# Third fp32 chunk, moved modulations, a moved bank and condition rows by way of DRAM in a two-block diffusion layer

## The chip, the cores and the metric

The kernel runs on one core of a Trainium2 chip. The metric is the device time of one execution in microseconds; three executions were timed, and one further execution was taken by the hardware profiler. Engines: PE multiplies matrices, ACT does activations, casts and copies, DVE does elementwise work, SP issues most of the DMAs. ACT issues some DMAs of its own on a second queue.

## The reference, cut to what matters

Two transformer blocks run one behind the other on one sequence `x` of 256 tokens and a context `ctx` of 256 tokens, both of width 1024, all in fp32. A condition vector for the first block and two more (for x and for ctx) for the second give shift, scale and gate of every sublayer.

```python
# block 1
mod = silu(c) @ w_ada + b_ada                       # six vectors of 1024
h = modulate(rms_norm(x, g_mix), sh_m, sc_m)
proj = h @ w_in                                     # q, k, v of two attentions, and gate logits
oa = moba_attention(qa, ka, va, rel_bias)           # softmax with a relative-position bias
ob = stick_breaking_attention(qb, kb, vb)
x = x + gt_m * ((sigmoid(g_a) * (oa @ w_br_moba) + sigmoid(g_b) * (ob @ w_br_sb)) @ w_out)
u = causal_depthwise_conv(modulate(rms_norm(x, g_ffn), sh_f, sc_f) @ w_up)
x = rms_norm(x + gt_f * ((gelu(u_gate) * u_val) @ w_down), g_final)
# block 2: an even layer (x and ctx: gated convolution and Fourier mixing), then an odd one
# (convolution, and window attention with the keys and values of ctx), each modulated by
# silu(cvec) @ w_mod + b_mod; a last rms_norm gives the output
```

## The kernel before

**Layout.** Activations are held with features on the 128 partitions: `xs` is `[128, 8 tiles, 512]`, in each tile 256 columns of x and then 256 of ctx. While block 1's first norm runs, the ctx half of `xs` holds the normalised x in fp32 (`h_first`). `proj` and the arrays of the stages share `arena`.

**Weights.** All weights come as 1 MB pieces of 128 x 2048, in the order of the list `ORDER` (`stream_order`, line 69): "lin" pieces are chunks of weight matrices, "mod" pieces the matrices of the modulations. SP loads them into four slots (`raw`) and issues a piece only when the piece that had its slot four earlier is done with (line 330). A lin chunk is cut in two on its way: ACT casts the high half `w_hi` (L390), DVE subtracts for the low half `w_lo` (L902), and PE makes three passes of it, high by high, high by low, low by high (`triple`, L1471): 48 matmuls of 256 columns for one half of the tokens. Three slots (`SPL`) hold such halves. In the FFN, PE also waits for DVE's work on `arena` (L1116). A mod piece never goes to PE: DVE multiplies it with the condition vector and adds up in one instruction (L869, two per piece for one condition vector, four where x and ctx have one each).

**Head.** Chunks 0 and 1 (`AS_LOADED`) aren't split: `load_as_it_is` brings them to `arena` and `first_chunks` (L1558) multiplies them in fp32 while x is still being normalised tile by tile. Ahead of that PE spreads the first condition row to all partitions by K=1 matmuls (`spread`, L1535), works on zeros (L1542), sums the squares of x (L1506), spreads two more condition rows by four such matmuls (L1535), and makes the table of bias rows (L1550). Chunk 2 is the first that is split, in two halves; PE starts on it when the first half of its low part is there.

**Projection and gate stage.** Chunks 0 to 11 give `proj`, taken out of PSUM by ACT (`take_out`, L467) from `bank[j % 2]`. In the gate stage the eight gate chunks 12 to 19 run between the pieces of both attentions, one pair of heads `p` in two of its eight steps `h`; from the second on, a pair opens with the values of the pair before it (L1656), and its scores follow (L1605, L1610). The bias of each head is a 128 x 256 tile (`trev`, three buffers) that ACT's queue loads from the DRAM scratch `diff` (`load_trev`, L444) and PE adds by L1610. Heads 0 to 2 are loaded during the projection, 3 and 4 at h = 0, 5 and 6 at h = 2, 7 at h = 4. ACT's queue also loads the ctx half of `xs` (L492).

**Later stages.** Branch and output chunks are 20 to 27, the FFN's 28 to 60, then the even layer's (LIN_EIN = 61 on), the odd layer's inputs (LIN_OIN = 76 to 88) and outputs (89 to 92). In the window loop (eight steps `p` of one input chunk each) PE computes the scores of p (L1970), a chunk, the transposes of p-1 (L1982) and the values of p-2 (L1994); DVE in step p takes maxima, then splits the chunk two steps ahead with the mods in front of it, then normalises the weights of p. In `xs_d` each partition's eight tiles lie 2 KB apart, so a load of one half moves runs of 1 KB.

## Time and profile before

| | us |
|---|---|
| three timed runs | 777.11, 778.62, 779.36 |
| their median | 778.62 |
| the profiled execution | 784.57 |
| its span, first to last instruction | 782.8 |
| PE busy in it | 760.3 (97%) |
| DVE busy | 643.3 (82%) |
| ACT busy | 386.4 (49%) |

The span is one execution; every duration below belongs to it. The profiled execution took 5.95 us more than the median of the timed ones. PE is busy nearly throughout, so the places of interest are the few at which it stands still and those at which its granted clock is under 1.00.

### The profile page before, as it was taken

The page shows a single profiled execution, that of the slowest core. Times are in us where ns is not written, and L with a number is a line of the kernel's source. Part 1 is how long each engine was busy: PE and PEld are TensorE (multiplying, and loading weights), DVE is VectorE, ACT ScalarE, POOL GpSimd, SP SyncE. Part 2 cuts the span into 40 slices and gives each one's busy share as a digit, 9 for nine tenths or more (in the row PEclk, how much of TensorE's full clock was granted, in tenths as well). Part 3 has the DMA queues.
Part 4 walks back from the last instruction along what each step waited for, and adds up shares of the span by engine and source line. Part 5 has one row for each costly group of instructions (what it writes and reads, how often), then busy time and mean ns, then how long its engine had stood idle before and what let it go on. Part 6 is the DMA issues. An engine that isn't in the chain of part 4 may idle for free.

```text
span 782.8 us, 13021 instructions
## 1 busy us (share of the span) xinstructions
PE 760.3 (97%) x5414; PEld 696.0 (89%) x5414; DVE 643.3 (82%) x1030; ACT 386.4 (49%) x530; POOL 1.3 (0%) x10
## 2 busy tenths in 40 slices
PE   8999997999999999999999999999999999899996
PEld 3699986999999999999999998888777899899995
DVE  5887784995897898999988769999989977976753
ACT  4544454557447545554537532321464355445752
POOL 0000000000000000000000000000000000000000
PEclk9899998999999999999999999999999999999998
DMA  9999995765563567656656251212105542854101
GB/s 356 418 392 385 359 384 208 254 228 194 190 254 128 208 224 264 260 221 238 248 214 216 81 187 56 97 66 107 55 0 214 213 149 95 321 179 144 58 2 54
DMA packets 25927, 154.94 MB, mean 198 GB/s; under 512 B 2660, under 2 KB 7309, under 8 KB 7821
## 3 DMA queue, kind: packets, MB, share of 16 engines
q1 hardware_dynamic: 22940, 150.37, 51.9%
q10 hardware_dynamic: 2930, 3.76, 1.5%
q8 instruction: 42, 0.69, 0.3%
q14 instruction: 15, 0.12, 0.0%
HBM read 153.06 MB, written 1.06 MB: 197 GB/s over the span
## 4 chain that ended last, share of the span: by engine, by line
PE 84%; DVE 7%; DMA 5%; ACT 2%; issue 1%; SPq 1%; DVEq 0%; ACTq 0%
PE psum L1471 70%; DMA consts<-diff 3%; DMA raw<-in_w 2%; DVE w_lo L902 2%; DVE w_lo L869 2%; PE psum L1506 1%; PE psum L1558 1%; PE psum L1806 1%; PE psum L1994 1%; PE psum L1970 1%; PE psum L1982 1%; PE psum L1792 1%; PE psum L1656 1%; DVE att L936 1%; PE psum L1641 1%
## 5 line engine op out<-in xcount | busy, mean ns | idle before, releaser
L1471 PE MATMUL psum<-h_hi,w_hi 128*128 128x256 f32 (+1 forms) x1296 | 392.1, 303 | 2.0 <-DVE arena L1116 0.8
L1471 PE MATMUL psum<-h_lo,w_hi 128*128 128x256 f32 (+1 forms) x1296 | 387.5, 299 | 0.0
L1471 PE MATMUL psum<-h_hi,w_lo 128*128 128x256 f32 (+1 forms) x1296 | 387.4, 299 | 0.0
L1471 PEld LDWEIGHTS psum<-h_hi,w_hi 128*128 128x128 f32 x1296 | 248.2, 192 | 12.9 <-issue 2.6
L1471 PEld LDWEIGHTS psum<-h_lo,w_hi 128*128 128x128 f32 x1296 | 248.4, 192 | 8.1 <-issue 0.5
L1471 PEld LDWEIGHTS psum<-h_hi,w_lo 128*128 128x128 f32 x1296 | 248.2, 192 | 7.5
L902 DVE TENSOR_TENSOR w_lo<-raw,w_hi 128x2048 fp32r<-128x2048 f32 x90 | 206.0, 2289 | 28.3 <-ACT w_hi L390 27.4
L390 ACT CAST w_hi<-raw 128x2048 fp32r<-128x2048 f32 x90 | 171.5, 1907 | 44.5 <-DMA raw<-in_w 39.8
L869 DVE SCALAR_TENSOR_TENSOR w_lo<-raw,cond 128x1024 fp32r<-128x1024 f32 x88 | 104.2, 1221 | 8.3 <-PE psum L1471 7.5
L869 DVE SCALAR_TENSOR_TENSOR w_lo<-raw,arena 128x1024 fp32r<-128x1024 f32 x48 | 56.8, 1220 | 8.7 <-ACT arena L440 6.9
L595 ACT ACTIVATE arena<-psum,vec 128x256 f32<-128x256 f32 x44 | 22.5, 566 | 58.6 <-DVE g_lo L1132 54.3
L1194 DVE SCALAR_TENSOR_TENSOR arena<-att,vec,arena 128x256 f32<-128x256 f32 x116 | 47.0, 480 | 0.1
L1471 PE MATMUL psum<-g_hi,w_hi 128*128 128x256 f32 x160 | 45.5, 285 | 0.0
L1471 PE MATMUL psum<-g_lo,w_hi 128*128 128x256 f32 x160 | 45.3, 283 | 0.0
L1471 PE MATMUL psum<-g_hi,w_lo 128*128 128x256 f32 x160 | 45.3, 283 | 0.0
L407 ACT ACTIVATE att<-xs 128x256 f32<-128x256 f32 x32 | 12.4, 412 | 44.3 <-DVE xs L1301 24.0
L1471 PEld LDWEIGHTS psum<-g_hi,w_hi 128*128 128x128 f32 x160 | 30.7, 192 | 0.1
L1471 PEld LDWEIGHTS psum<-g_lo,w_hi 128*128 128x128 f32 x160 | 30.7, 192 | 0.0
L1471 PEld LDWEIGHTS psum<-g_hi,w_lo 128*128 128x128 f32 x160 | 30.7, 192 | 0.0
L1111 DVE SCALAR_TENSOR_TENSOR arena<-psum,vec,arena 128x255 f32<-128x255 f32 x44 | 19.2, 477 | 10.7 <-ACT arena L595 10.7
L424 ACT ACTIVATE h_hi<-att,modv 128x256 fp32r<-128x256 f32 x48 | 22.6, 504 | 8.4 <-DVE att L936 8.4
L1194 DVE SCALAR_TENSOR_TENSOR att<-arena,att 128x256 f32<-128x256 f32 x56 | 22.5, 480 | 0.0
(234 smaller groups left out, 764.4 us busy)
## 6 DMA issues: line engine op xcount, KB each, us to landing
raw<-in_w SPq DMA_DIRECT2D x139, 1024.0 KB, 4.9
arena<-in_w SPq DMA_DIRECT2D x2, 1024.0 KB, 12.0
xs<-in_xs SPq DMA_DIRECT2D x1, 1024.0 KB, 10.0
consts<-diff ACTq DMA_DIRECT2D x8, 128.0 KB, 8.7
xs<-in_xs ACTq DMA_DIRECT2D x1, 1024.0 KB, 21.8
out<-xs SPq DMA_DIRECT2D x2, 384.0 KB, 2.8
consts<-in_c ACTq DMA_DIRECT2D x1, 512.0 KB, 3.5
arena<-in_c ACTq DMA_DIRECT2D x1, 448.0 KB, 3.2
```

What stands on the lines that cost most here:

```text
L390: nc.scalar.copy(w_hi[:, slot, :], raw[:, rslot, :]).then_inc(sem("hi_done"), 1)
L407: nc.scalar.activation(square_tmp(name)[:, k, :], xs[:, k, s * T:(s + 1) * T], ACT.Square).then_inc(sem(f"sq_{name}"), 1)
L424: nc.scalar.activation(h_hi[:, k, s * T:(s + 1) * T], norm_tmp[:, k, :], ACT.Identity, bias=shift_col(sh, k, v), scale=1.0).then_inc(sem(" ...
L595: nc.scalar.activation(dst[:, t, :], (src or bank[which])[:, t * T:(t + 1) * T], ACT.Identity, bias=col("b_conv", tile), scale=col("w_conv ...
L869: last = nc.vector.scalar_tensor_tensor(w_lo[:, slot, D * t:D * (t + 1)], raw[:, rslot, D * t:D * (t + 1)], 1.0, c, ALU.mult, ALU.mult, ac ...
L902: nc.vector.tensor_tensor(w_lo[:, slot, :], raw[:, rslot, :], w_hi[:, slot, :].bitcast(F32), ALU.subtract).then_inc(sem("lo_done"), 1)
L936: nc.vector.scalar_tensor_tensor(norm_tmp[:, k, :], xs[:, k, s * T:(s + 1) * T], coef[:, at + k:at + k + 1], rstd_of, ALU.mult, ALU.mult). ...
L1111: me.mark(nc.vector.scalar_tensor_tensor(dst[:, t, 1:T], src[:, t * T:(t + 1) * T - 1], col("w_conv", 44 + tile), dst[:, t, 1:T], ALU.mult ...
L1194: nc.vector.scalar_tensor_tensor(out, src, weight, acc, ALU.mult, ALU.add).then_inc(sem("conv_tap"), 1)
L1471: last = mm(out, w[a], x[b], start=start and n == 0, stop=stop and n == 2, skip_group_check=skip)
L1506: last = mm(bank[2 + s][:, s * T:(s + 1) * T], ones, square_tmp(name)[:, k, :], start=(k == 0), stop=(k == KT - 1))
L1558: last = mm(halves(bank[j])[m], w_first[:, j, a:a + P], h_first[:, k, :], start=(k == 0 and m == 0), stop=(k == KT - 1), skip_group_check= ...
```

## The change

- **Head.** `AS_LOADED` is 3: chunk 2 too is loaded as it is and multiplied in fp32, on `bank[2]`; the orders of `first_chunks` and of `ORDER` follow, and chunk 3 is the first that is split, in one piece. The four K=1 matmuls that spread two condition rows become 18 matmuls on zeros.
- **Condition rows.** The two rows are loaded to one partition, put through silu, stored in `diff` behind the bias rows, and read back from there to all 128 partitions at h = 0 of the gate stage (1 MB on ACT's queue, behind heads 3 and 4). DVE waits for it at h = 4.
- **ctx.** Its load moves from the front of the gate stage to h = 4.
- **Moved bank.** Chunk 11 of the projection goes to `wide[:, 3]`; the gate stage waits for 11 evacuations, and for the twelfth at h = 1.
- **Moved mods.** One goes from the FFN to the even layer's chunk LIN_EIN + 2; four go from in front of LIN_OIN + 4 to + 7 to in front of LIN_OIN + 7 to + 10.
- **Layout.** `xs` is `[128, 2, 8, 256]`, in DRAM too; each half is one run of 8 KB per partition, for the loads and the stores.

On PE, in the head, L1535 spreads condition rows (`arena`, one row), L1542 works on zeros, L1506 sums squares, L1550 makes bias rows, L1558 is the fp32 chunks and L1471 the first split one. Before:

```order
L1535 MATMUL psum<-arena 128x512 x2
L1542 MATMUL psum<-zeros 128x512 x14
L1506 MATMUL psum<-att,c 128x256 x8
L1535 MATMUL psum<-arena 128x512 x4
L1550 MATMUL psum<-arena,rel 8x384
L1558 MATMUL psum<-xs,arena 128x256 x32
L1471 MATMUL psum<-h_hi,w_hi 128x256
```

After:

```order
L1545 MATMUL psum<-arena 128x512 x2
L1552 MATMUL psum<-zeros 128x512 x14
L1516 MATMUL psum<-att,c 128x256 x8
L1557 MATMUL psum<-zeros 128x512 x18
L1560 MATMUL psum<-arena,rel 8x384
L1568 MATMUL psum<-xs,arena 128x256 x48
L1481 MATMUL psum<-h_hi,w_hi 128x256
```

Eighteen matmuls on zeros stand where four spreads stood, and sixteen more fp32 matmuls stand ahead of the first split chunk.

On ACT at the start of the gate stage, L467 takes out chunk 11, the DMA rows are its queue's (`xs<-in_xs` is ctx, `consts<-diff` are bias tiles), and L500 is the softmax of a pair. Before:

```order
L390 CAST w_hi<-raw 128x2048
L467 ACTIVATE arena<-psum 128x512
L492 DMA xs<-in_xs 128x8x256
L444 DMA consts<-diff 128x256 x2
L500 ACTIVATE att,small<-psum,small 128x128
L500 ACTIVATE att,small<-psum,small 128x256
```

After:

```order
L400 CAST w_hi<-raw 128x2048
L477 ACTIVATE arena<-psum 128x512
L457 DMA consts<-diff 128x256 x2
L551 DMA cond<-diff 128x2048
L511 ACTIVATE att,small<-psum,small 128x128
L511 ACTIVATE att,small<-psum,small 128x256
```

The bias tiles no longer stand behind ctx; the condition rows stand behind the bias tiles.

On DVE at the entry of the window loop, L869 is a mod, L902 a low half, L1365 to L1372 the maxima of a step. Before:

```order
L1356 TENSOR_TENSOR arena<-arena 128x256
L869 SCALAR_TENSOR_TENSOR w_lo,modv<-raw,cond 128x1024 x2
L902 TENSOR_TENSOR w_lo<-raw,w_hi 128x2048
L869 SCALAR_TENSOR_TENSOR w_lo,modv<-raw,cond 128x1024 x2
L902 TENSOR_TENSOR w_lo<-raw,w_hi 128x2048
L1365 TENSOR_REDUCE small<-psum 128x1 x2
L1368 SCALAR_TENSOR_TENSOR small<-small 128x2
L1372 TENSOR_TENSOR small<-small,vec 128x2
L869 SCALAR_TENSOR_TENSOR w_lo,modv<-raw,cond 128x1024 x2
L902 TENSOR_TENSOR w_lo<-raw,w_hi 128x2048
```

After:

```order
L1366 TENSOR_TENSOR arena<-arena 128x256
L917 TENSOR_TENSOR w_lo<-raw,w_hi 128x2048 x2
L1375 TENSOR_REDUCE small<-psum 128x1 x2
L1378 SCALAR_TENSOR_TENSOR small<-small 128x2
L1382 TENSOR_TENSOR small<-small,vec 128x2
L917 TENSOR_TENSOR w_lo<-raw,w_hi 128x2048
```

The mods that stood in front of the first three low halves are gone from there and come in the steps p = 1 to 4.

The diff, cut to its core (the renaming of `xs[:, k, s * T:(s + 1) * T]` to `xs[:, s, k, :]` is left out):

```diff
-AS_LOADED = 2
+AS_LOADED = 3
...
-        n = int(j >= 2) if j < LIN_GATE else 0 if j == LIN_GATE else ...
+        n = 1 + (j == AS_LOADED) if j < LIN_GATE else 0 if j == LIN_GATE else ...
...
-        n = int(j in [ffn_down(c) for c in range(1, FF_STEPS - 3)] + [ffn_up(0) + 1, ffn_up(10) + 1])
+        n = int(j in [ffn_down(c) for c in range(1, FF_STEPS - 3)] + [ffn_up(0) + 1])
...
-        n = 2 if j == LIN_EOUT + 4 else int(j == LIN_EIN + 3 or LIN_EOUT < j < LIN_EOUT + 4 or LIN_OIN + 4 <= j < LIN_OIN + 8)
+        n = 2 if j == LIN_EOUT + 4 else int(j in (LIN_EIN + 2, LIN_EIN + 3) or LIN_EOUT < j < LIN_EOUT + 4 or LIN_OIN + 7 <= j < LIN_OIN + 11)
...
+        def first_bank(j):
+            return bank[2] if j == 2 else bank[j % 2]
+        def proj_bank(j):
+            return wide[:, 3, :] if j == LIN_GATE - 1 else first_bank(j)
...
-                    sp.dma_start(xs[:, :, 0:T], xs_d[:, :, 0:T]).then_inc(sem("x_loaded"), 16)
+                    sp.dma_start(xs[:, 0, :, :].rearrange("p k n -> p (k n)"), xs_d[:, 0, :]).then_inc(sem("x_loaded"), 16)
...
+                elif r == 6:
+                    load_as_it_is(1)
                 elif r == 7:
-                    load_as_it_is(1)
+                    load_as_it_is(2)
...
+            act.dma_start(cond[0:1, :, :], bass.AP(cond_d.tensor, D, [[0, 1], [D, 2], [1, D]])).then_inc(sem("cond_rows"), 16)
...
-            nc.scalar.activation(cond_row[:, D:3 * D], cond_row[:, D:3 * D], ACT.Silu).then_inc(sem("cond_row_ready"), 1)
+            nc.scalar.activation(cond[0:1, :, :], cond[0:1, :, :], ACT.Silu).then_inc(sem("cond_rows_silu"), 1)
+            act.wait_ge(sem("cond_rows_silu"), 1)
+            act.dma_start(bass.AP(diff_d.tensor, 3072, [[0, 1], [D, 2], [1, D]]), cond[0:1, :, :]).then_inc(sem("cond_stored"), 16)
...
-            for v in range(2):
-                act.wait_ge(sem("cond_spread"), 4 + 2 * v)
-                nc.scalar.copy(cond[:, v, :], wide[:, 2 * v:2 * v + 2, :].rearrange("p b n -> p (b n)")
-                               ).then_inc(sem("cond_ready"), 1)
...
-            act.dma_start(xs[:, :, T:2 * T], xs_d[:, :, T:2 * T]).then_inc(sem("ctx_loaded"), 16)
+            act.wait_ge(sem("cond_stored"), 16)
...
+                if h == 0:
+                    act.dma_start(cond[:, :, :], bass.AP(diff_d.tensor, 3072, [[0, P], [D, 2], [1, D]])).then_inc(sem("cond_ready"), 16)
+                if h == 4:
+                    act.dma_start(xs[:, 1, :, :].rearrange("p k n -> p (k n)"), xs_d[:, 1, :]).then_inc(sem("ctx_loaded"), 16)
...
-            pe.wait_ge(sem("cond_row_ready"), 1)
-            for n in range(2, 6):
-                spread(n)
+            pe.wait_ge(sem("cond_ada_ready"), 2)
+            for n in range(18):
+                mm(bank[1], zeros[:, 0:P], zeros[:, :], start=True, stop=True)
...
-            first_chunks(0, range(6))
+            first_chunks(0, range(4))
             pe.wait_ge(sem("first_loaded1"), 16)
-            first_chunks(1, range(6))
-            first_chunks(0, (6, 7))
-            first_chunks(1, (6, 7))
+            first_chunks(1, range(4))
+            first_chunks(0, (4, 5))
+            first_chunks(1, (4, 5))
+            pe.wait_ge(sem("first_loaded2"), 16)
+            first_chunks(2, range(6))
+            for j in range(AS_LOADED):
+                first_chunks(j, (6, 7))
...
-            pe.wait_ge(sem("proj_evac"), 12)
+            pe.wait_ge(sem("proj_evac"), LIN_GATE - 1)
...
+                    if h == 1:
+                        pe.wait_ge(sem("proj_evac"), LIN_GATE)
```

## Rows read from the trace of the kernel before

**Rows 1.** Waits of PE, longest first: engine, output, line, releaser; total us, times, longest

```profile
PE psum L1610 <- DMA consts<-diff: 5.8, 1, 5.8
...
PE psum L1471 <- DVE arena L1116: 0.8, 1, 0.8
...
PE psum L1605 <- ACT arena L467: 0.7, 1, 0.7
```

**Rows 2.** Timeline of PE, 17 to 46 us: start, duration, engine, line, operation

```profile
16.93 3.98 PE L1535 MATMUL psum<-arena 1*128 1x512 f32 x8
...
22.29 6.05 PE L1558 MATMUL psum<-xs,arena 128*128 128x256 f32 x16
29.10 10.71 PE L1558 MATMUL psum<-xs,arena 128*128 128x256 f32 x48 [0.76 <-ACT xs L431]
```

**Rows 3.** Stretches: length, busy us per engine (count), granted clock, DMA share, GB/s

```profile
21.00:25.00 4.00, 4.00 (x8) 2.18 (x7) 4.00 (x10) 4.00 (x9) 0.00 (x0) 0.50 1.01 420
118.00:124.00 6.00, 1.49 (x5) 1.31 (x6) 0.00 (x0) 0.00 (x0) 0.00 (x0) 0.60 0.67 248
680.00:690.00 10.00, 10.00 (x76) 9.46 (x75) 9.24 (x20) 5.93 (x10) 0.00 (x0) 0.88 0.81 297
687.80:696.80 9.00, 9.00 (x83) 8.28 (x82) 6.48 (x12) 5.94 (x12) 0.00 (x0) 1.00 0.75 284
696.80:705.80 9.00, 9.00 (x84) 8.27 (x82) 5.05 (x10) 4.42 (x9) 0.00 (x0) 1.00 0.35 117
```

**Rows 4.** Timeline of PE, 107 to 109 us: bf16 columns at full clock

```profile
107.97 0.40 PE L1625 MATMUL psum<-mask 128*128 128x128 bf16 x4
108.18 0.36 PE L1471 MATMUL psum<-h_hi,w_hi 128*128 128x256 f32 x1
```

**Rows 5.** Timeline of SP's queue, 0 to 18 us: start and duration of issue

```profile
1.66 1.86 SPq L339 DMA_DIRECT2D xs<-in_xs  x1
...
10.97 0.43 SPq L335 DMA_DIRECT2D arena<-in_w  x1
```

**Rows 6.** Timeline of DVE, 30 to 50 us: the low half of chunk 4

```profile
48.69 2.29 DVE L902 TENSOR_TENSOR w_lo<-raw,w_hi 128x2048 fp32r<-128x2048 f32 x1 [1.06 <-ACT w_hi L390]
```

**Rows 7.** Timeline of ACT and its queue, 96 to 145 us

```profile
97.70 0.63 ACTq L492 DMA_DIRECT2D xs<-in_xs  x1
100.81 0.82 ACTq L444 DMA_DIRECT2D consts<-diff  x2
```

**Rows 8.** DMA issues of the page: KB each, median us from issue to landing

```profile
xs<-in_xs SPq DMA_DIRECT2D x1, 1024.0 KB, 10.0
consts<-diff ACTq DMA_DIRECT2D x8, 128.0 KB, 8.7
xs<-in_xs ACTq DMA_DIRECT2D x1, 1024.0 KB, 21.8
```

**Rows 9.** Timeline of PE, 110 to 165 us: openings of pairs (L1656)

```profile
114.10 0.87 PE L1656 MATMUL psum<-att,arena 128*64 128x256 f32 x8
...
141.01 0.87 PE L1656 MATMUL psum<-att,arena 128*64 128x256 f32 x8
...
160.12 0.87 PE L1656 MATMUL psum<-att,arena 128*64 128x256 f32 x8
```

**Rows 10.** Timeline of DVE, 440 to 470 us: the pause ahead of modulation 38

```profile
454.74 1.23 DVE L869 SCALAR_TENSOR_TENSOR w_lo<-raw,cond 128x1024 fp32r<-128x1024 f32 x1 [7.50 <-PE psum L1471]
```

**Rows 11.** Timeline of ACT, 673 to 677 us: a cast waiting for weights

```profile
675.08 1.90 ACT L390 CAST w_hi<-raw 128x2048 fp32r<-128x2048 f32 x1 [5.51 <-DMA raw<-in_w]
```

**Rows 12.** Timeline of PE, 676 to 700 us: steps of the window loop

```profile
678.38 1.52 PE L1970 MATMUL psum<-arena 64*128 64x256 f32 x8 [2.34 <-ACT att L811]
...
687.84 1.13 PE L1970 MATMUL psum<-arena 64*128 64x256 f32 x8
...
695.80 1.09 PE L1994 MATMUL psum<-consts,arena 128*64 128x128 f32 x16
696.83 1.14 PE L1970 MATMUL psum<-arena 64*128 64x256 f32 x8
```

More of the change, by code:

```diff
@@ L71, in stream_order @@
     m = MOD_FIRST
-    for j in range(2, LIN_BR + 3):
+    for j in range(AS_LOADED, LIN_BR + 3):
         order += [("lin", j)]
-        n = int(j >= 2) if j < LIN_GATE else 0 if j == LIN_GATE else 2 if j in (LIN_GATE + 2, LIN_GATE + 4) else int(j <= LIN_BR)
+        n = 1 + (j == AS_LOADED) if j < LIN_GATE else 0 if j == LIN_GATE else 2 if j in (LIN_GATE + 2, LIN_GATE + 4) else int(j <= LIN_BR)
         order += [("mod", m + k) for k in range(n)]
@@ L167, in build @@
         cond_ada = gate[:, 3072:4096]
-        cond_row, ones_row = arena[0:1, 0:3 * D], arena[0:1, 3 * D:3 * D + P]
+        cond_row, ones_row = arena[0:1, 0:D], arena[0:1, D:D + P]
         onehot = gate[0:33, 2048:2432]
@@ L451, in _ @@
                 square("mix", k)
+            load_ln_exp()
             rstd_of("mix")
@@ L461, in _ @@
             first_tiles((6, 7))
-            split(2)
+            split(AS_LOADED)
+            shift_hi("mix", (6, 7))
             def take_out(j):
                 act.wait_ge(sem("lin_done"), LIN_OPEN + j + 1)
-                nc.scalar.activation(proj[:, j, :], bank[j % 2][:, :], ACT.Copy,
+                nc.scalar.activation(proj[:, j, :], proj_bank(j), ACT.Copy,
                                      scale=QK if j % 6 < 2 else 1.0).then_inc(sem("proj_evac"), 1)
-            take_out(0)
-            shift_hi("mix", (6, 7))
+            for j in range(AS_LOADED):
+                take_out(j)
+            split(AS_LOADED + 1)
             act.dma_start(consts[:, 0:512], c1_d[:, 0:512]).then_inc(sem("c1_loaded"), 16)
-            for j in range(1, LIN_GATE):
+            for j in range(AS_LOADED, LIN_GATE):
                 split(j + 2)
@@ L990, in _ @@
             first_scaled(3, 4, "coef_ready", 1)
-            rslot = RAW_OF_LIN[AS_LOADED] % RAW
-            for n, (hi, lo) in enumerate((("first_hi_half", "first_lo_half"), ("hi_done", "lo_done"))):
-                part = slice(D * n, D * (n + 1))
-                dve.wait_ge(sem(hi), 1)
-                nc.vector.tensor_tensor(w_lo[:, AS_LOADED, part], raw[:, rslot, part], w_hi[:, AS_LOADED, part].bitcast(F32),
-                                        ALU.subtract).then_inc(sem(lo), 1)
+            split(AS_LOADED)
             first_lo(3, 4)
-            for j in range(1, LIN_GATE):
+            for j in range(AS_LOADED - 1, LIN_GATE):
                 split(j + 2)
@@ L1557, in first_chunks @@
                         a = 256 * k + P * m
-                        last = mm(halves(bank[j])[m], w_first[:, j, a:a + P], h_first[:, k, :],
+                        last = mm(halves(first_bank(j))[m], w_first(j)[:, a:a + P], h_first[:, k, :],
                                   start=(k == 0 and m == 0), stop=(k == KT - 1), skip_group_check=True)
@@ L1563, in _ @@
             pe.wait_ge(sem("first_loaded0"), 16)
-            first_chunks(0, range(6))
+            first_chunks(0, range(4))
             pe.wait_ge(sem("first_loaded1"), 16)
-            first_chunks(1, range(6))
-            first_chunks(0, (6, 7))
-            first_chunks(1, (6, 7))
-            pe.wait_ge(sem("proj_evac"), 1)
-            for m in range(2):
-                for k in range(KT):
-                    if m == 0 and k == 0:
-                        pe.wait_ge(sem("first_lo_half"), 1)
-                    if m == 0 and k == 4:
-                        pe.wait_ge(sem("lo_done"), 1)
-                    if m == 0:
-                        tile_ready("mix")(k)
-                    last = triple(halves(bank[0])[m], whl(AS_LOADED, 256 * k + P * m, P), hhl(k, 0, T), k == 0, k == KT - 1)
-            last.then_inc(sem("lin_done"), 1)
-            for j in range(AS_LOADED + 1, LIN_GATE):
+            first_chunks(1, range(4))
[3 more added lines that the diff above has]
+            first_chunks(2, range(6))
+            for j in range(AS_LOADED):
+                first_chunks(j, (6, 7))
+            for j in range(AS_LOADED, LIN_GATE):
                 pe.wait_ge(sem("proj_evac"), j - 1)
                 if j % 6 < 4:
-                    features(j, j % SPL, halves(bank[j % 2]), 0, T)
+                    features(j, j % SPL, halves(bank[j % 2]), 0, T, ready=tile_ready("mix") if j == AS_LOADED else None)
                 else:
-                    tokens(j, j % SPL, halves(bank[j % 2]), 0)
+                    tokens(j, j % SPL, halves(proj_bank(j)), 0)
             def q_of(h, branch, a, b):
@@ L2193 @@
     aps = [nc.dram_tensor("in_" + k, v.shape, F32, kind="ExternalInput").ap() for k, v in arrays.items()]
-    diff = nc.dram_tensor("diff", (8, 384), F32).ap()
-    out = nc.dram_tensor("out", (P, KT, T), F32, kind="ExternalOutput").ap()
+    diff = nc.dram_tensor("diff", (5120,), F32).ap()
+    out = nc.dram_tensor("out", (P, KT * T), F32, kind="ExternalOutput").ap()
     build(nc, *aps, diff, out)
     r = run(nc, [{"in_" + k: v for k, v in arrays.items()}], core_ids=[0])
-    return r.results[0]["out"].transpose(2, 1, 0).reshape(1, T, D)
+    return r.results[0]["out"].reshape(P, KT, T).transpose(2, 1, 0).reshape(1, T, D)
```

62 lines of the change are left out of this document (30 added, 32 removed).

## The prediction

> **What bounds the kernel now.** PE is busy for 760.3 of the span's 782.8 us (both in the table), so time is to be had where PE stands still, and where its granted clock is under 1.00. I read PE's waits first: of those whose place the change touches there are three, 5.8 us for a bias tile, 0.8 us in the FFN, 0.7 us for an evacuation ahead of the gate stage [rows 1]. A fourth, 2.34 us, stands at the second step of the window loop [rows 12]. Next I read stretches with the granted clock: it was 0.50 at 21 to 25 us, behind matmuls with one row of weights; 0.60 in a stretch that holds the first of these waits, and 0.88 just behind the last [rows 3]. A clock of 0.50 is the lower of the two levels, 1.2 of 2.4 GHz. So a wait costs more than its own length, and I price each by two like periods of PE, one with the wait and one without. Last I followed each wait back through the engine that PE waited for.
>
> **The gate stage: -7.8.** PE opens pair 1 at 114.10, stands for 5.83 us on `consts<-diff`, and opens pair 2 at 141.01 and pair 3 at 160.12 [rows 1, 9]. The two periods hold the same work: 26.91 and 19.11, so the wait with its aftermath costs 7.80. The tile was issued at 100.81, behind the ctx load issued at 97.70 on the same queue [rows 7]. ctx landed 21.8 us after its issue, so at 119.5, while the median bias tile took 8.7 [rows 8]. With ctx gone from there, tile 3 lands by about 109.5 and is needed by about 114 to 116: the wait goes. What is late next? Tiles 5 and 6 are issued behind the 1 MB of condition rows. The trace has no read of one DRAM row by all partitions. Its bounds are a 1 MB load, 10.0 on SP's queue and 21.8 on ACT's, and eight times a tile of an eighth of the size, 69.6 [rows 8]. I take 21.8, the same size on the same queue in the same stage: issued at about 100, landed at 122. Tile 5 is needed at about 133 (pair 2 opens at 141.01 - 7.8 - 2.1, and 1.7 us later it needs its tiles), and DVE wants the rows at h = 4, at about 131. That leaves some 9 us, and ctx, now at h = 4, is first read hundreds of microseconds later. Cost of the detour: nothing, covered by those 9 us.
>
> The trace shows a tile kept back for as long as the load ahead of it on its queue. The Trainium skill ("DMA: Bandwidth & Descriptors", section "Issuing engines are not separate DMA queues") says that transfers of all issuing engines run on the same 16 DMA engines and interleave. By that rule alone, 1 MB of condition rows in the place of 1 MB of ctx would load the engines as before and the wait would stay; that is rival C. The row that speaks against it: the DMA share was 0.67 in the very stretch of the wait, so the engines had room and the tile still wasn't there [rows 3].
>
> **The moved bank: -0.7.** PE waits 0.7 us for the take-out of chunk 11 [rows 1]. On a bank of its own, chunk 11 is needed as `proj` only at h = 1, one gate chunk later; ACT takes it out in between, with nothing of PE's behind it.
>
> **Mod 37: -0.8.** The 0.8 us in the FFN is PE waiting for DVE on `arena` [rows 1]; the mod in front of that chunk is four instructions of 1.22, and moved away it takes 4.9 us from DVE there, more than the wait. In its new place DVE sits idle for 7.50 us ahead of the next mod [rows 10], so 4.9 more are covered. Were that cover gone, up to 4.9 would show.
>
> **The window loop: -3.8.** The second step waits 2.34 us for ACT's exponentials [rows 12]. ACT's cast ahead of them waited 5.51 us for weights [rows 11], whose slot was freed late since DVE did a mod of 2.4 us ahead of each low half. The step with the wait's aftermath takes 687.84 - 678.38 = 9.46. The next takes 696.83 - 687.84 = 8.99 and has the values (L1994) in it for the first time, 696.83 - 695.80 = 1.03, which the step before hasn't. So the aftermath is 9.46 - (8.99 - 1.03) = 1.50, and the term 2.34 + 1.50 = 3.84. The mods go to steps 1 to 4, where a step is 9.0 us and DVE is busy for 6.48 (step 2) or 5.05 (step 3) [rows 3]: with 2.4 more, 8.9 and 7.5. Step 2 is tight, but the low half split there is for a chunk two steps on, and the weights that DVE normalises behind it are read by PE a whole chunk later. So I count nothing there; rival D counts it.
>
> **The head: -1.4, between -2.5 and +1.3.** What ends the head is the low half of chunk 4, which DVE starts at 48.69 and ends at 50.98, behind a cast that waited for its weights [rows 6]; the DMA engines are full all through (share 1.01) [rows 3]. Up to this piece the old order loads x, 8 mods, 2 fp32 chunks, lin 2, 3, 4 and mods 8, 9; the new one x, 8 mods, 3 fp32 chunks, lin 3, 4 and mods 8, 9: as many megabytes, so the split of chunk 4 starts no later, and no earlier but for x itself. The issue of x took SP 1.86 us against 0.43 for a weight chunk [rows 5], the one row that shows what runs of 1 KB cost; all pieces behind it come up to 1.4 earlier. I take that whole difference as the term. PE has to keep up. Before, four spreads took 16.93 to 20.9, and the clock was 0.50 behind them: the first 16 fp32 records took 6.05 us and the next 48 took 10.71, 0.22 each [rows 2]; 32 matmuls leave these 64 records, so a matmul leaves two. At full clock the first 16 would have taken 3.5, 2.5 less. Now 18 matmuls on zeros stand there. Four of 128 bf16 columns take 0.21 [rows 4], so one of 512 takes 0.21 at full clock, and 18 take 3.8: PE comes out of them at 20.7, as before out of the spreads. Three fp32 chunks are 48 matmuls, 96 records, 21.4 us at full clock; with the bias rows and a pause or two for tiles PE is at chunk 3 at about 43.5. A split chunk takes some 5.8 (a window step of 8.99 less scores, transposes and values of about 1.05 each [rows 12]), so chunk 3 ends at 49.3, and chunk 4's low half at 50.98 - 1.4 = 49.6: the loads decide, by little. If the zeros run at half clock they take 7.6, and everything behind is late by 3.8 less the 2.5: +1.3. If the pieces come earlier still and PE keeps the whole 2.5, -2.5. No row shows x in runs of 8 KB; between the two ends I stay with the row on its issue.
>
> The Trainium skill ("DMA: Bandwidth & Descriptors", section "Specifications") puts the least transfer for line rate at 512 B, so runs of 1 KB would already run at full rate and x would gain nothing. By that rule the head's term would be about 0: rival B.
>
> **The sum.** -7.8 - 0.7 - 0.8 - 3.8 - 1.4 = -14.5 on the profiled execution, 784.57 to 770.1. The median of the runs is 5.95 less than that execution; the waits are the same work in both, so I take the sum off the median: 778.62 - 14.5 = 764.1. The stores at the end, in longer runs, I count at nothing: the three of them move under 1 MB with nothing of PE's behind.
>
> **Rivals.** (B) The head gives nothing or loses: term 0 to +1.3, so 765.5 to 766.8. For it: PE's records in the projection stand edge to edge, so any delay of a low half shows, and no row shows the new loads. Against it: the 0.50 clock, whose cause is removed. (C) The bias tile stays late, at pair 1 or, behind the condition rows, at pair 2: 764.1 + 7.8 = 771.9. Against it: the tile now stands ahead of the 1 MB. (D) The mods cost in the window loop what they cost ahead of it: step 2 runs full, its maxima come late, PE waits for the exponentials; the gain of 3.8 halves or goes: 766.0 to 767.9. For it: 8.9 of 9.0; against it: the two-step lead. (E) Slower: the condition rows take so long from one DRAM row that tile 5 and DVE's wait at h = 4 hold PE. DVE's queue then holds the low halves of the gate chunks, for which PE waits next. It decides from a landing about 27 us after issue; to be slower by 2.3 us it must cost 16.8, so land after some 44 us. At the bound of 69.6 it would cost 42.6: 806.7. For it: tiles of an eighth need 8.7; against it: much of these 8.7 is the queue's fullness, not size.
>
> **How the numbers follow.** Forecast 0.62 (763.0 to 765.4: the head's term from -2.5 to just under B's), B 0.18, D 0.10, C 0.05, E 0.04, more gained than the ends allow 0.01. Forecast, B and D hold 0.90; they reach from 763.0 to 767.9, and with half the runs' spread, 1.1, at each end the range is 761.9 to 769.0. A measurement of this kernel can tell about 0.3%, 2.3 us, from no change. All cases but E lie below 776.3: faster 0.96; E gives slower 0.03 and same 0.01.
>
> **What would show it.** In the trace of after: no wait of L1610 for `consts<-diff`, and pairs 1 and 2 both near 19.1 apart; no wait for chunk 11's evacuation; no wait for `arena` in the FFN; steps of the window loop at 8.0 and 9.0 without a wait for ACT; a granted clock near 1.00 from 17 to 29 us, chunk 4 at about 49.8. The prediction is wrong if a wait appears at DVE's h = 4, if the zeros show a clock of 0.50, or if the projection's chunks stand further apart than before.

## The result, and the profile after

The changed kernel took 770.95 us (median of 7 executions, 770.74 to 771.58), the kernel before 777.11 beside it (7 executions, 775.26 to 782.6): a ratio of 0.9913, 95% interval 0.9885 to 0.9941, some 6.2 us less. The forecast was 764.1, in a range of 761.9 to 769.0: the direction was right, the gain less than half of the 14.5 us forecast, the time 1.95 us above the range.

The profiled execution of the changed kernel took 770.95 too, its span was 768.8 us. Read against the first profile of before, 784.57, the fall is 13.6 us, nearly the sum of the prediction. So on that execution, which wasn't like the others, the sum came out to within 0.9 us. The waits of PE in the profile after (engine, output, line, releaser; total us, times, longest):

```profile
PE psum L1545 <- DMA arena<-in_cond: 2.3, 1, 2.3
PE psum L1568 <- DMA arena<-in_w: 2.0, 1, 2.0
PE psum L1481 <- DVE w_lo L917: 1.3, 1, 1.3
```

The waits of [rows 1] for the bias tile, for DVE's `arena` and for chunk 11's evacuation are gone; two in the head are new, 2.0 us for the first fp32 weights and 1.3 us for a low half. The openings of pairs 1 and 2 of the gate stage (timeline of PE: start, duration), against [rows 9]:

```profile
113.39 0.87 PE L1659 MATMUL psum<-att,arena 128*64 128x256 f32 x8
...
132.49 0.87 PE L1659 MATMUL psum<-att,arena 128*64 128x256 f32 x8
```

The period is 132.49 - 113.39 = 19.10, as forecast, against 26.91. The first four steps of the window loop, against [rows 12], of which the second had the wait:

```profile
659.27 1.13 PE L1975 MATMUL psum<-arena 64*128 64x256 f32 x8
...
666.36 1.13 PE L1975 MATMUL psum<-arena 64*128 64x256 f32 x8
...
674.33 1.13 PE L1975 MATMUL psum<-arena 64*128 64x256 f32 x8
...
683.32 1.13 PE L1975 MATMUL psum<-arena 64*128 64x256 f32 x8
```

They stand 7.09, 7.97 and 8.99 apart; no wait, no aftermath. The head on PE (zeros, fp32 chunks, first matmul of chunk 4), against [rows 2]:

```profile
14.95 4.05 PE L1557 MATMUL psum<-zeros 128*128 128x512 bf16 x18
...
21.71 22.62 PE L1568 MATMUL psum<-xs,arena 128*128 128x256 f32 x96 [1.97 <-DMA arena<-in_w]
...
51.39 0.36 PE L1481 MATMUL psum<-w_hi,h_hi 128*128 128x256 f32 x1 [1.31 <-DVE w_lo L917]
```

The zeros took 4.05, PE came out of them at 19.0 instead of 20.9, and then waited 1.97 us for weights; chunk 4 began at 51.39 with a wait of 1.31, where it began at 51.31 before without one. The granted clock was 1.00 in the zeros (15 to 19 us) and again from 25 to 29, but behind the wait for weights it fell once more, to 0.57 where it was 0.50 before [rows 3]:

```profile
21.00:25.00 4.00, 3.29 (x9) 2.71 (x10) 4.00 (x9) 1.98 (x5) 0.00 (x0) 0.57 1.02 424
```

The prediction wanted it near 1.00 from 17 to 29. The DMA issues of ACT's queue, against [rows 8]:

```profile
consts<-diff ACTq DMA_DIRECT2D x8, 128.0 KB, 6.8
cond<-diff ACTq DMA_DIRECT2D x1, 1024.0 KB, 10.5
xs<-in_xs ACTq DMA_DIRECT2D x1, 1024.0 KB, 8.2
```

The condition rows landed in 10.5 us, at the low end of the bounds taken; rival E was far off.

### The profile page after: what moved, and what is told of

The parts are those of the page before. It is cut to its first block, busy times and chain, and to the rows that moved or that the text cites. A ratio compares the mean times of both kernels' runs of the same rounds, so it can differ in the third digit from the quotient of the medians.

```text
span 768.8 us, 13004 instructions
## 1 busy us (share of the span) xinstructions
PE 755.4 (98%) x5408; PEld 693.2 (90%) x5408; DVE 641.6 (83%) x1028; ACT 382.7 (50%) x526; POOL 1.3 (0%) x10
## 4 chain that ended last, share of the span: by engine, by line
PE 91%; DMA 4%; DVE 3%; ACT 1%; issue 0%; SPq 0%; DVEq 0%
PE psum L1481 78%; DMA raw<-in_w 4%; PE psum L1516 2%; DVE w_lo L884 1%; PE psum L1811 1%; PE psum L1975 1%; PE psum L1999 1%; PE psum L1987 1%; PE psum L1797 1%; PE psum L1659 1%; PE psum L1644 0%; PE psum L1614 0%; PE psum L1779 0%; PE psum L1776 0%; PE psum L1860 0%; PE psum L1844 0%
## 5 line engine op out<-in xcount | busy, mean ns | idle before, releaser
L1481 PE MATMUL psum<-h_hi,w_hi 128*128 128x256 f32 (+1 forms) x1280 | 386.9, 302 | 1.1 <-DVE h_lo L1277 0.5
L1481 PE MATMUL psum<-h_hi,w_lo 128*128 128x256 f32 (+1 forms) x1280 | 382.5, 299 | 0.0
L1481 PE MATMUL psum<-h_lo,w_hi 128*128 128x256 f32 (+1 forms) x1280 | 382.5, 299 | 0.0
L1481 PEld LDWEIGHTS psum<-h_hi,w_hi 128*128 128x128 f32 x1280 | 244.6, 191 | 11.7 <-issue 2.6
L1481 PEld LDWEIGHTS psum<-h_lo,w_hi 128*128 128x128 f32 x1280 | 244.8, 191 | 8.0 <-issue 0.5
L1481 PEld LDWEIGHTS psum<-h_hi,w_lo 128*128 128x128 f32 x1280 | 244.7, 191 | 7.6
L1481 PE MATMUL psum<-g_lo,w_hi 128*128 128x256 f32 x160 | 45.3, 283 | 0.0
L1481 PE MATMUL psum<-g_hi,w_lo 128*128 128x256 f32 x160 | 45.3, 283 | 0.0
L1568 PE MATMUL psum<-xs,arena 128*128 128x256 f32 x96 | 22.6, 400 | 2.0 <-DMA arena<-in_w 2.0
## 6 DMA issues: line engine op xcount, KB each, us to landing
cond<-diff ACTq DMA_DIRECT2D x1, 1024.0 KB, 10.5
```

The source lines that it names most:

```text
L1481: last = mm(out, w[a], x[b], start=start and n == 0, stop=stop and n == 2, skip_group_check=skip)
L1568: last = mm(halves(first_bank(j))[m], w_first(j)[:, a:a + P], h_first[:, k, :], start=(k == 0 and m == 0), stop=(k == KT - 1), skip_group_ ...
```

## The experiments

Three theories came first. **Theory 1**: the wait for the bias tile in the first profile was peculiar to that execution, and the other timed ones hardly had it; then the lost gain is the gate stage's term. **Theory 2**: it was the window loop's wait that varied. **Theory 3**: neither, the loss is one that no wait shows. For the head a second set asked why nothing came of it.

### The kernel before once more

No edit.

> The kernel before, unchanged, to see another execution of it in a profile beside many timed ones. Theory 1 (the bias tile's wait varies): the 5.8 us that PE waited for the bias tile belong to the one execution profiled first; here the wait is under 2 us, the second window step still waits 2.3 us, and the span is near 775. Theory 2 (the window loop's wait varies): the tile's wait is again 5 to 6 us, the window step's is gone. Theory 3 (neither): both waits are there in full, the span is near 782, and timed runs are shorter for a reason that no wait shows.

776.85 us (12 executions, 775.16 to 782.7), beside 776.85 (23) of the kernel before. The profiled one took 776.87, span 775.1. Openings of pairs 1 and 2, and the first three window steps, on PE:

```profile
114.22 0.87 PE L1656 MATMUL psum<-att,arena 128*64 128x256 f32 x8
...
133.32 0.87 PE L1656 MATMUL psum<-att,arena 128*64 128x256 f32 x8
...
661.10 1.13 PE L1970 MATMUL psum<-arena 64*128 64x256 f32 x8
...
670.68 1.13 PE L1970 MATMUL psum<-arena 64*128 64x256 f32 x8 [2.42 <-ACT att L811]
...
680.13 1.13 PE L1970 MATMUL psum<-arena 64*128 64x256 f32 x8
```

No wait at the tile: 133.32 - 114.22 = 19.10, the period of the changed kernel. The window step's wait is there, 2.42. That is Theory 1. The two profiles of before differ by 784.57 - 776.87 = 7.70 in time, and by as much, 141.01 - 133.32 = 7.69, at the opening of pair 2, where pair 1 opens within 0.12. ctx landed in (issues of the page: KB, us to landing)

```profile
xs<-in_xs ACTq DMA_DIRECT2D x1, 1024.0 KB, 14.1
```

14.1 us instead of 21.8 [rows 8]. The tile that pair 1 needs was issued at 100.93 and landed 12.9 us later, at 113.8 (in the first profile 21.6 later, at 122.4); PE took it at 116.64. It was in time by 2.8 us.

### ctx moved alone

```diff
-            act.dma_start(xs[:, :, T:2 * T], xs_d[:, :, T:2 * T]).then_inc(sem("ctx_loaded"), 16)
...
+                if h == 4:
+                    act.dma_start(xs[:, :, T:2 * T], xs_d[:, :, T:2 * T]).then_inc(sem("ctx_loaded"), 16)
```

> The kernel before, with only the ctx load moved from the front of the gate stage to h = 4, behind the bias tiles. Theory 1: the wait for the tile is gone in the profile, but the median falls by under 2 us, since ordinary executions hardly had it. Theory 2 and theory 3: the median falls by the whole period difference, 7.8 us, to about 769.

776.67 us (12 executions, 774.96 to 779.12), ratio to before 0.9994 (0.9981 to 1.0006). So in the middle of the executions the step on which more than half of the forecast gain rested gave nothing. Theories 2 and 3 fall, and Theory 1's bound of 2 us holds. The profiled one took 775.11, and its trace has one more thing to tell: the second window step waits as ever,

```profile
670.41 1.13 PE L1970 MATMUL psum<-arena 64*128 64x256 f32 x8 [2.41 <-ACT att L811]
```

but the clock behind the wait (stretches; the last three numbers are granted clock, DMA share, GB/s) stayed up,

```profile
670.00:680.00 10.00, 9.59 (x80) 8.67 (x81) 9.76 (x18) 5.85 (x13) 0.00 (x0) 1.00 0.77 279
```

where in the profile of `before_again`, 776.87, it fell behind the same wait:

```profile
670.00:680.00 10.00, 9.32 (x66) 8.91 (x66) 9.79 (x17) 4.36 (x10) 0.00 (x0) 0.83 0.75 277
```

So the aftermath, 1.50 us in the prediction, is itself there in one execution and absent in another.

### The odd layer's modulations moved alone

```diff
-LIN_OIN + 4 <= j < LIN_OIN + 8
+LIN_OIN + 7 <= j < LIN_OIN + 11
```

> The kernel before, with only the four modulations of the odd layer's inputs moved three chunks later. Theory 1: the median falls by 3.8 us (2.34 of wait and 1.50 of aftermath). Theory 2: it falls by under 1 us. Theory 3: it falls by something between.

773.0 us (5 executions, 772.7 to 773.71) against 776.85: -3.85, the term of the window loop to a tenth, and a spread of 1.0 us where ctx moved alone left 4.2. No wait was left at the second step.

### Both moved

The two diffs above together.

> The kernel before with the ctx load at h = 4 and the four modulations late. Theory 1a (the executions of 775 to 779 differ by what follows the window step's wait, and the tile only makes the rare ones above 780): all within 1 us, 772.5 to 773.1, as with the modulations alone. Theory 1b (the spread of 775 to 779 comes from ctx and the tile): the spread is narrower than with the modulations alone and the median lower by 0.5 us or more.

772.91 us (5, 772.51 to 773.05): the same as with the modulations alone. Theory 1a holds; ctx early in the gate stage costs the usual execution nothing.

### ctx put back in the changed kernel

```diff
+            act.dma_start(xs[:, 1, :, :].rearrange("p k n -> p (k n)"), xs_d[:, 1, :]).then_inc(sem("ctx_loaded"), 16)
...
-                if h == 4:
-                    act.dma_start(xs[:, 1, :, :].rearrange("p k n -> p (k n)"), xs_d[:, 1, :]).then_inc(sem("ctx_loaded"), 16)
```

> The changed kernel, with only the ctx load put back to the front of the gate stage, now in runs of 8 KB and with the condition rows behind the tiles. Theory 1: the median rises by 0 to 2 us. Theory 2 and theory 3: it rises by up to 7.8 us.

770.71 us (5, 770.43 to 770.8), no more than with ctx late. In runs of 8 KB ctx landed in 9.1 us.

### ctx and the condition rows ahead of the tile

As the last, and the load of the condition rows moved with ctx.

> The changed kernel, with ctx and the condition rows, 2 MB, both on ACT's queue ahead of bias tiles 3 and 4, to have the tile late in every execution. Theory 1 (the wait for the tile is real when the tile is late, and costs its length and an aftermath of the clock): tile 3 lands at 120 to 126, PE waits 4 to 10 us at pair 1 and the time rises by 1 to 1.4 times the wait, 775 to 784. Rival (the first profiled execution lost its 7.8 us to something else that only came together with the wait): no wait or no rise.

770.69 us (5, 770.49 to 771.48), no wait. My price for the place on the queue was wrong here: 2 MB ahead of the tile still let it land in time. The two loads:

```profile
xs<-in_xs ACTq DMA_DIRECT2D x1, 1024.0 KB, 9.1
cond<-diff ACTq DMA_DIRECT2D x1, 1024.0 KB, 13.7
```

### ctx back, in runs of 1 KB

`ctx_early`, and in DRAM x and ctx side by side in each tile again (the load of x changes with it):

```diff
-    xs = np.stack([z.T.reshape(8, P, T).transpose(1, 0, 2).reshape(P, KT * T) for z in (x, cx)], 1)
+    xs = np.ascontiguousarray(np.concatenate([x.T.reshape(8, P, T), cx.T.reshape(8, P, T)], 2).transpose(1, 0, 2))
...
-            act.dma_start(xs[:, 1, :, :].rearrange("p k n -> p (k n)"), xs_d[:, 1, :])
+            act.dma_start(xs[:, 1, :, :], xs_d[:, :, T:2 * T])
```

> The changed kernel with ctx in front of the gate stage and x and ctx in runs of 1 KB, as before the change. Theory L (it is the short runs that make ctx, and the tile behind it, slow in some executions): ctx lands 11 to 22 us after its issue against 9.1 in runs of 8 KB, and among the timed executions some lie 1 us or more above the others; the median is 771.4. Theory Q (the place on the queue alone makes the tile late): no more late than with runs of 8 KB, all within 1 us.

771.43 us (5, 771.09 to 772.62). ctx landed later than in runs of 8 KB,

```profile
xs<-in_xs ACTq DMA_DIRECT2D x1, 1024.0 KB, 13.7
```

and one of five executions lies 1.2 us above the median. Theory L in part: the runs lengthen ctx by half, but not enough to make the tile late in the profiled execution. Run length is not enough by itself: at h = 4, the later place, ctx landed in 8.7 to 8.9 us in runs of 1 KB (`ctx_late`, `both_late`, `x_1kb`) and in 8.2 in runs of 8 KB (above).

### Both ahead, in runs of 1 KB

The last two together: 2 MB ahead of the tile, one of them in short runs.

> The changed kernel with ctx and the condition rows both ahead of bias tiles 3 and 4, and x and ctx in runs of 1 KB: with runs of 8 KB the tiles were just in time, and ctx in runs of 1 KB alone lands some 4 us later. Theory 1 (a late tile costs its wait and a third more): PE waits 2 to 6 us for the tile at pair 1 and the time rises from 771.4 by 1 to 1.4 times the wait, to between 774 and 780. Rival (the tile is on time by some other way whatever stands ahead of it): no wait, 771.4.

773.18 us in the middle of 7, and from 771.17 to 780.3: now the executions differ as those of before do. The profiled one is the longest, 780.3. Its two loads, the openings of pairs 1 and 2, and the wait between them:

```profile
xs<-in_xs ACTq DMA_DIRECT2D x1, 1024.0 KB, 17.4
cond<-diff ACTq DMA_DIRECT2D x1, 1024.0 KB, 21.8
...
113.89 0.87 PE L1657 MATMUL psum<-att,arena 128*64 128x256 f32 x8
...
123.58 0.80 PE L1611 MATMUL psum<-consts 128*128 128x128 f32 x2 [7.11 <-DMA consts<-diff]
...
142.00 0.87 PE L1657 MATMUL psum<-att,arena 128*64 128x256 f32 x8
```

The rows landed 21.8 us after their issue, the tile 22.9 after its own at 100.60, PE waited 7.11 us for it, and the period was 142.00 - 113.89 = 28.11: 9.0 above 19.10, 1.27 times the wait (1.34 in the first profile of before). The execution is 8.9 above the 771.4 of `x_1kb`. So a late tile costs what the prediction said; what it doesn't have is the same lateness in every execution. That was the reading that failed.

### ctx in runs of 256 B

`mods_late`, with ctx in four loads of 64 columns each.

```diff
-            act.dma_start(xs[:, :, T:2 * T], xs_d[:, :, T:2 * T]).then_inc(sem("ctx_loaded"), 16)
+            for a in range(T, 2 * T, 64):
+                act.dma_start(xs[:, :, a:a + 64], xs_d[:, :, a:a + 64]).then_inc(sem("ctx_loaded"), 16)
...
-            act.wait_ge(sem("ctx_loaded"), 16)
+            act.wait_ge(sem("ctx_loaded"), 64)
```

> The kernel before with the four modulations of the odd layer late (773.0 by itself), and ctx in front of the gate stage loaded in runs of 256 B, in four DMAs, so that it takes longer and the bias tile behind it is late in every execution. Theory 1 (a late tile costs its wait and about a third more, but it is late only in rare executions of the kernel before): the tile's wait is in the profile, 4 us or more, and the median is above 773.0 by the wait and up to 1.4 times it. Rival (the 7.8 us of the first profile were something else): 773.0, or a rise that the wait doesn't account for.

782.72 us (6, 780.88 to 784.23), 9.7 above the 773.0 of `mods_late`, but not by the way I expected: the tile was in time. ACT stood still while it issued the four loads (ACT and its queue, then PE):

```profile
97.59 9.63 ACTq L493 DMA_DIRECT2D xs<-in_xs  x4
...
108.84 0.37 ACT L501 ACTIVATE att<-psum,small 128x128 f32<-128x128 f32 x1 [10.66 <-issue]
...
111.87 1.54 PE L1634 MATMUL psum<-c,att 128*128 128x128 f32 x6 [5.46 <-DVE att L1017]
```

9.63 us of issue; the softmax behind it started at 108.84, and PE waited 5.46 us for what DVE made of that. The clock behind the wait:

```profile
112.00:116.00 4.00, 4.00 (x21) 3.27 (x22) 3.55 (x4) 2.06 (x4) 0.00 (x0) 0.50 0.12 29
```

0.50, the lower level, once more. In the profile the whole came to 780.88 - 773.0 = 7.9 for a wait of 5.46.

### The head: x in runs of 1 KB

The changed kernel once more on the same chip as the next three:

> The changed kernel, unchanged, as the base for its variants on the same chip. Both theories of the head expect 770.5 to 771.5, chunk 4 at about 51.4 and PE waiting 1.1 to 1.4 us there for a low half.

770.79 us (4, 770.7 to 770.9). Then the changed kernel with the DRAM layout of `ctx_early_1kb`:

> The changed kernel, with x and ctx in DRAM in runs of 1 KB again, as before the change. Theory A (the runs cost nothing: the loads ahead of chunk 4 move the same bytes at the same pace): same time within 0.3 us, chunk 4 at 51.4. Theory B (the longer issue delays all pieces behind it, as the prediction had it, and the saving was eaten by something else): 1.4 us slower, chunk 4 at 52.8.

771.36 us (5, 771.14 to 771.44): 0.57 more, between the two theories. Chunk 4 began 0.7 later than the 51.23 of `after_again` (PE, then SP's queue):

```profile
51.92 0.36 PE L1481 MATMUL psum<-w_hi,h_hi 128*128 128x256 f32 x1 [1.31 <-DVE w_lo L917]
...
1.65 0.65 SPq L350 DMA_DIRECT2D xs<-in_xs  x1
2.35 3.06 SPq L341 DMA_DIRECT2D raw<-in_w  x2
```

The issue of x took 0.65 us instead of 0.47, and the two loads behind it 3.06 instead of 1.10. x itself landed in 9.5 us, against 9.4 in `after_again`. The Trainium skill ("DMA: Bandwidth & Descriptors", "Specifications") has runs of 512 B and more at line rate. These two landings agree with it, and so do those of ctx at h = 4; those of ctx in front of the gate stage, 13.7 against 9.1, don't.

Where the 0.6 us come from is not followed to the end. In short runs SP is through with x and the two loads behind it at 5.41 us and not at 3.24. But the pieces behind those wait for a free slot, and of these 2.2 us little is left there: the third fp32 chunk is issued 0.4 later (16.73 against 16.33), the three pieces behind it 0.14 later (19.07 against 18.93). So a shorter issue of x doesn't bring all pieces behind it forward, as the prediction had it. The delay first stands whole at mod 7, which waited 2.80 us for its weights and not 2.23, and started on DVE at 35.52 and not at 34.85.

Nor is the 1.86 us of x's issue [rows 5], from which the term was made, a steady price: the same runs take 0.65 here, and 0.85 to 1.95 in six profiles of the kernel before and its variants.

### The head: one modulation less ahead of chunk 4

DVE's timeline in the profile after: mod 7, the low half of chunk 3, mods 8 and 9, the low half of chunk 4.

```profile
34.99 1.22 DVE L884 SCALAR_TENSOR_TENSOR w_lo<-raw,arena 128x1024 fp32r<-128x1024 f32 x1 [2.68 <-DMA raw<-in_w]
...
41.05 2.29 DVE L917 TENSOR_TENSOR w_lo<-raw,w_hi 128x2048 fp32r<-128x2048 f32 x1 [2.37 <-ACT w_hi L400]
...
44.06 1.22 DVE L884 SCALAR_TENSOR_TENSOR w_lo<-raw,arena 128x1024 fp32r<-128x1024 f32 x1
...
46.53 1.23 DVE L884 SCALAR_TENSOR_TENSOR w_lo<-raw,arena 128x1024 fp32r<-128x1024 f32 x1
...
48.95 2.29 DVE L917 TENSOR_TENSOR w_lo<-raw,w_hi 128x2048 fp32r<-128x2048 f32 x1
```

Mod 7 waited 2.68 us for its weights, since a third fp32 chunk is now loaded ahead of it; the tiles that need it, and then the first low half, came after it (41.05, with 2.37 of wait for ACT); and behind that stand two modulations, 44.06 to 48.95, before chunk 4's low half. Before, one stood there, and that low half started at 48.69 [rows 6]. The weights of chunk 4 weren't what it waited for: their cast was done at 47.59 (45.67 + 1.92 on ACT), 1.4 before DVE came to them.

```diff
-        n = 1 + (j == AS_LOADED) if j < LIN_GATE else ...
+        n = 1 + (j == 8) if j < LIN_GATE else ...
```

> The changed kernel, with the second of the two modulations that stand between chunks 3 and 4 moved behind chunk 8. Theory A (the head ends when the pieces up to chunk 4 have landed and DVE is through with the two mods; one piece of 1 MB less is some 2.6 us): chunk 4 starts at about 50.1 without a wait, 1.1 to 1.4 us faster. Theory B (PE's own order sets it): no change. A third way: the wait comes back at a later chunk of the projection, whose loads are as dense, and nothing is left of the gain.

770.62 us (4, 770.2 to 771.05) against 770.79. Chunk 4 no longer waits, but

```profile
80.15 0.35 PE L1481 MATMUL psum<-h_hi,w_hi 128*128 128x256 f32 x1 [1.12 <-DVE w_lo L917]
```

chunk 9 does, 1.12 us: the third way. So at these two places in the projection the piece costs about the same.

```diff
-        n = 1 + (j == AS_LOADED) if j < LIN_GATE else 0 if j == LIN_GATE else 2 if j in (LIN_GATE + 2, LIN_GATE + 4) else ...
+        n = 1 if j < LIN_GATE else 0 if j == LIN_GATE else 2 if j in (LIN_GATE + 2, LIN_GATE + 4, LIN_BR) else ...
```

> The changed kernel, with the second modulation between chunks 3 and 4 moved out of the projection altogether, behind the first branch chunk, where DVE and the DMA engines have room. Theory A (one piece and 2.4 us of DVE too many in the head and the projection, which is fed as fast as it is used): the wait of 1.0 to 1.3 us ahead of chunk 4 goes and comes back nowhere: 769.6 to 769.9. Theory C (the projection's pace is set by its remaining pieces): a wait of about 1 us appears at a later chunk again, as with the modulation behind chunk 8: 770.6 to 770.9.

775.98 us (11, 775.32 to 776.88), on another chip than the 770.79: 5.2 slower. The projection lost its wait, but the modulation, four instructions there, stood in DVE's queue ahead of the low part of the last attention values (waits of PE):

```profile
PE psum L1481 <- DVE h_lo L1038: 4.7, 1, 4.7
```

I had looked at DVE's idle time behind that place, and not at who waits for the instruction in between. The third place is the front of the FFN's third chunk, where DVE's idle time lay ahead of a low half that PE never waited for:

```diff
-        n = 1 + (j == AS_LOADED) if j < LIN_GATE else ...
+        n = 1 if j < LIN_GATE else ...
...
-... + [ffn_up(0) + 1])
+... + [ffn_up(0) + 1, ffn_up(1)])
```

> The changed kernel with the second modulation between chunks 3 and 4 moved to the front of the FFN's third chunk, where DVE stood idle for 4.4 us and the DMA engines for 10. Theory A (the head ends with DVE's queue ahead of chunk 4, one modulation too many): chunk 4 starts at about 50.1 without a wait, none comes back, 769.6 to 769.9. Theory C (the projection's pace gives it back): a wait of about 1 us at a later chunk, 770.6 to 770.9.

769.89 us (4, 769.8 to 769.98), ratio to before 0.991 (0.989 to 0.9931): 0.9 below the changed kernel's 770.79 (another chip), and the fastest of all. Chunk 4's low half starts at 46.91 on DVE, 2.04 earlier than in the profile after, and PE doesn't wait for it. Pair 1 opens at 111.89, 1.50 earlier than 113.39; at the window loop 1.14 are left (658.13 against 659.27):

```profile
111.89 0.87 PE L1659 MATMUL psum<-att,arena 128*64 128x256 f32 x8
...
658.13 1.14 PE L1975 MATMUL psum<-arena 64*128 64x256 f32 x8
```

### The head: no zeros

```diff
-            for n in range(18):
+            for n in range(0):
```

> The changed kernel without its 18 matmuls on zeros. Theory A (the loads and DVE set the head): the clock at 21 to 29 us is lower, PE reaches chunk 3 up to 2.5 us later than 44.3, still before or about when its weights allow, and the time rises by 0 to 1.5 us. Theory B (PE's own work sets the head): it rises by 2.5 us or more.

770.47 us (4, 770.29 to 770.69), on another chip than the 770.79: 0.3 less than with the zeros. PE waits 3.93 us for the first fp32 weights, and the clock is at its lower level behind that (PE, then the stretch):

```profile
21.98 23.28 PE L1568 MATMUL psum<-xs,arena 128*128 128x256 f32 x96 [3.93 <-DMA arena<-in_w]
...
21.00:25.00 4.00, 3.02 (x7) 2.48 (x8) 4.00 (x10) 2.25 (x6) 0.00 (x0) 0.50 1.02 426
```

The fp32 chunks end at 45.3 instead of 44.3, and that costs nothing: it comes out of the slack of 1.0 to 1.3 us that PE has ahead of chunk 4. Its low half ends at 50.64 in this profile, and PE takes it up at 50.84 without a wait. Theory A; the clock that the zeros were to keep up is worth nothing here.

### The moved bank and the moved modulation of the FFN, undone

`bank_back`: `proj_bank(j)` returns `first_bank(j)`, and the gate stage waits for all of `LIN_GATE` evacuations.

> The changed kernel, with chunk 11 on its old bank and the gate stage waiting for all twelve evacuations. The step of the prediction: PE waits 0.7 us for the evacuation again, 0.7 us slower. The rival: the wait is taken up by slack that the gate stage has, no change.

771.52 us (5, 771.33 to 771.63): 0.73 more, with the wait that the prediction named.

```profile
PE psum L1608 <- ACT arena L477: 0.7, 1, 0.7
```

`mod_back`: `[ffn_up(0) + 1, ffn_up(10) + 1]`, and only `LIN_EIN + 3` in the even layer.

> The changed kernel, with the one modulation of the FFN back in its old place. The step of the prediction: PE waits 0.8 us for DVE there again, and the time rises by 0.8 to 1.1 us. The rival: the wait is taken up behind it, no change.

771.72 us (5, 771.57 to 771.89), 0.9 more, on another chip than the 770.79; the wait is

```profile
PE psum L1481 <- DVE arena L1126: 0.8, 1, 0.8
```

as in [rows 1].

## Why the prediction was right or wrong

Between the second profile of before (776.87) and the profile after (770.95) the fall can be followed from place to place: 0.83 at the opening of pair 1 (114.22 to 113.39), the same 0.83 at pair 2, 1.83 at the first window step (661.10 to 659.27), 4.32 at the second, 5.80 at the third, 6.3 at the end.

- **The sum, taken off the median: the step that failed.** "The waits are the same work in both" was false. The profiled execution was 5.2 us longer than the longest of the three timed ones, and what made it long was one row, the tile's wait: without it, in `before_again`, the execution is 7.70 shorter. Of 90 timed executions of the kernel before four took more than 780 us. That these were executions with a late tile is argued from `ahead_1kb`, whose longest execution showed the wait; no trace of the four exists.
- **The gate stage, -7.8.** Right for the execution it was read from (26.91 to 19.10), and the price of a late tile was met again, 9.0 for 7.11 of wait. In the middle of the executions there was no wait to remove: `before_again` shows none, `ctx_late` gained nothing. With the change the executions lie from 770.74 to 771.58 and not from 775.26 to 782.6. The window loop's part of that spread went with the modulations; that the move of ctx keeps away the long executions is likely but not shown, since they are four in 90.

  One argument was misread besides. Against rival C the prediction set a DMA share of 0.67 in the wait, "so the engines had room". That is a mean over 118 to 124, and the tile landed at 122.4. Up to there the engines were nearly full, and only behind it idle (stretches of the first profile):

```profile
118.00:119.00 1.00, 0.00 (x0) 0.00 (x0) 0.00 (x0) 0.00 (x0) 0.00 (x0) 1.00 1.11 298
120.00:121.00 1.00, 0.00 (x0) 0.00 (x0) 0.00 (x0) 0.00 (x0) 0.00 (x0) 0.50 0.95 396
123.00:124.00 1.00, 1.00 (x5) 0.82 (x5) 0.00 (x0) 0.00 (x0) 0.00 (x0) 0.50 0.10 39
```

  So that row says nothing against rival C. No profile of the changed kernel shows a late tile, but neither does `before_again`, so its move is no proof against C either. What was late can be narrowed down in the first profile. SP's queue (q1) and ACT's (q10) from 101 to 113 us, then from 113 to 123 (packets, MB, share of the 16 engines):

```profile
q1 hardware_dynamic: 457, 3.30, 69.2%
q10 hardware_dynamic: 1291, 1.28, 33.3%
...
q1 hardware_dynamic: 452, 3.24, 84.3%
q10 hardware_dynamic: 30, 0.03, 0.9%
```

  ctx and the two tiles are 1.31 MB together. Nearly all of it had moved by 113, as much as in `before_again` (1.30); the last 30 packets, 0.03 MB, were spread over ten more us, while SP's queue moved 3.24 MB. Why these were held back in one execution and not in another stays open. That runs of 1 KB have part in it is shown by ctx in front of the gate stage (13.7 against 9.1, and 17.4 against 9.1 with both ahead), but not at h = 4.
- **The moved bank, -0.7:** 0.73. **The window loop, -3.8:** 3.85 by itself. **Mod 37, -0.8:** 0.9 undone, 1.0 in the traces.
- **The head, -1.4: rival B, mis-sized by about 1.3.** 114.22 to 113.39 is 0.83, of which the bank is 0.69. Chunk 4's low half was to end at 49.6 and ended at 51.24 (48.95 + 2.29). The runs of 8 KB gave 0.6 and not 1.4, since the pieces behind x wait for slots (`x_1kb`), and what they gave the queue of DVE took: I counted the bytes ahead of chunk 4, which are the same, and not the instructions ahead of its low half on DVE, of which one modulation more now stands between the last two low halves, nor mod 7 behind a third fp32 chunk. `mod_ffn` bears it out: with one modulation away from there, pair 1 opens 1.50 us earlier.
- **The base.** The median of before was 778.62 of 3 executions on record and lay between 776.7 and 777.1 in all later comparisons. Put together: 764.1, + 7.8 (gate), + 1.3 (head), - 0.7 (what is left over: FFN, window and end gave more than forecast, by the two traces 0.2, 0.1 and 0.5), - 1.6 (base) = 770.9.

## What to carry to other kernels

Before a wait is taken off a median, see whether the profiled execution lies among the timed ones; if it lies above them, ask which of its waits the others lack, above all waits for a transfer that arrives a few us before or after its use. A step that moves work out of one place needs both queues counted: the bytes ahead of it and the instructions ahead of it on the engine that makes the last piece. A share read over a stretch that reaches past the end of a wait mixes two states; end the stretch where the wait ends. Idle time behind an instruction covers a moved one only if nobody waits for the instruction itself.
